# Reordering two sets of tokens ahead of the expert queries in a fused decoder block

### What is the reference?

```python
def decoder_block(x):
    xn = rms_norm(x, norm1_g)
    cb, cc, cu, q, k, v, g_conv, g_attn = split(xn @ w_in)
    y_conv = short_conv_mixer(cb, cc, cu, conv_w, w_out_conv)
    y_attn = diff_attention(rope(q), rope(k), v) @ w_out_attn
    mixed = sigmoid(g_conv) * y_conv + sigmoid(g_attn) * y_attn
    h = x + mixed @ w_o
    h = h + peer_ffn(rms_norm(h, norm2_g), w_q, keys1, keys2, u_tab, v_tab)
    return rms_norm(h, final_norm_g)

def peer_ffn(xn, w_q, keys1, keys2, u_tab, v_tab):
    q = (xn @ w_q).reshape(B, S, 8, 2, 128)             # 8 heads
    s1, s2 = q[..., 0, :] @ keys1.T, q[..., 1, :] @ keys2.T   # 128 keys each
    t1, i1 = top_k(s1, 16)
    t2, i2 = top_k(s2, 16)
    top, ix = top_k(all 256 sums of t1 and t2, 16)
    experts = i1[ix // 16] * 128 + i2[ix % 16]          # of 16384
    gates = softmax(top)
    act = gelu(einsum('btd,bthkd->bthk', xn, u_tab[experts])) * gates
    return einsum('bthk,bthkd->btd', act, v_tab[experts])
```

### Which lines change?

Set 1's attention output, mixing, output projection, transposes and sum of squares now stand ahead of set 0's queries on TensorE; VectorE and ScalarE follow the same order, so that set 0's search comes after set 1's norm. Set 1's sum of squares gets a bank and a column of its own. The queries of a unit go over the weight chunks outside and over the two halves of the features inside; before, the halves were outside.

```diff
@@ -72,6 +72,7 @@
 HT_BANKS = (3, 0)
 Y_BANKS = (2, 6)
 SUM_BANKS = (7, 5)
+H_SUM_BANKS = (7, 2)
 SCORE_BANKS = (4, 0, 5, 1)
 PAIR_ORDER = (3, 2, 1, 0)
 LOADS = chunks("k", [0, 1, 2]) + [(n, i) for i in range(3) for n in "cu"]
@@ -754,7 +755,7 @@
                 act.wait_ge(h_ready, 2 * k + 2)
                 act.activation(junk_a[:, 0:QW], h_sb[:, k], ACT.Square, accum_out=stat[:, k:k + 1]).then_inc(h_sq, 1)
                 act.wait_ge(h_sum, k + 1)
-                act.activation(std[:, 0:1], bank[:, 7, 0:1], ACT.Sqrt, scale=1.0 / D, bias=eps[:, 0:1]).then_inc(h_std, 1)
+                act.activation(std[:, k:k + 1], bank[:, H_SUM_BANKS[k], 0:1], ACT.Sqrt, scale=1.0 / D, bias=eps[:, 0:1]).then_inc(h_std, 1)
 
             def routing(u):
                 act.wait_ge(rs2_ready, u % SETS + 1)
@@ -802,10 +803,10 @@
 
             mixed_turned(0)
             mean_root(0)
-            routing(0)
             mixed_turned(1)
             spread_rows()
             mean_root(1)
+            routing(0)
             routing(1)
             x_rows(0)
             x_rows(1)
@@ -834,13 +835,13 @@
             v.memset(idle_in[:], 0.0).then_inc(idle_set, 1)
             v.memset(eps[:], EPS).then_inc(eps_set, 1)
 
-            def inverse_root(rs, mean, width, ready, count=1):
+            def inverse_root(rs, mean, width, ready, count=1, at=0):
 
 
                 n = rs.shape[-1]
                 own.after(v.tensor_scalar(ms_eps[:, 0:n], mean, 1.0 / width, EPS, ALU.mult, ALU.add))
                 dve.wait_ge(ready, count)
-                own.after(v.reciprocal(rs_0[:, 0:n], std[:, 0:n]))
+                own.after(v.reciprocal(rs_0[:, 0:n], std[:, at:at + n]))
                 own.after(v.scalar_tensor_tensor(rs_t[:, 0:n], rs_0[:, 0:n], -0.5, rs_0[:, 0:n], ALU.mult, ALU.mult))
                 own.after(v.tensor_tensor(rs_t[:, 0:n], rs_t[:, 0:n], ms_eps[:, 0:n], ALU.mult))
                 return v.scalar_tensor_tensor(rs, rs_t[:, 0:n], 1.5, rs_0[:, 0:n], ALU.add, ALU.mult)
@@ -1054,7 +1055,7 @@
             def hidden_root(k):
 
                 dve.wait_ge(h_std, k + 1)
-                inverse_root(rs_2[:, k:k + 1], bank[:, 7, 0:1], D, h_std, k + 1).then_inc(rs2_ready, 1)
+                inverse_root(rs_2[:, k:k + 1], bank[:, H_SUM_BANKS[k], 0:1], D, h_std, k + 1, k).then_inc(rs2_ready, 1)
 
             def gained(k):
 
@@ -1125,7 +1126,6 @@
                 own.after(v.max_index(cidx[:, 0:8], cval[:, 0:8], sums))
                 if u == 0:
                     decode(u, 1, 8)
-                    mix_set(1)
                 own.after(v.match_replace(cand2[:], cval[:, 0:8], sums, LOW))
                 own.after(v.max(cval[:, 8:16], cand2[:]))
                 own.after(v.max_index(cidx[:, 8:16], cval[:, 8:16], cand2[:]))
@@ -1182,10 +1182,11 @@
             hidden_added(0)
             hidden_turned(0)
             hidden_root(0)
-            route(0)
+            mix_set(1)
             hidden_added(1)
             hidden_turned(1)
             hidden_root(1)
+            route(0)
             gained(0)
             gained(1)
             route(1)
@@ -1478,17 +1479,17 @@
 
                 pe.wait_ge(tables_made, PAIR_MADE)
                 pe.wait_ge(h_sq, k + 1)
-                pe.matmul(bank[:, 7, 0:1], pair, stat[:, k:k + 1], start=True, stop=True).then_inc(h_sum, 1)
+                pe.matmul(bank[:, H_SUM_BANKS[k], 0:1], pair, stat[:, k:k + 1], start=True, stop=True).then_inc(h_sum, 1)
 
             def unit_queries(u):
 
                 name, k = f"p{u // SETS}", u % SETS
-                for j in range(2):
-                    pe.wait_ge(hgT_ready, 2 * k + j + 1)
-                    for part in range(CHUNKS):
-                        if j == 0 and k == 0:
-                            pe.wait_ge(*landed(name, part))
-                        w = chunk_in(name, part).rearrange("p (c n) -> p c n", c=2)
+                pe.wait_ge(hgT_ready, 2 * k + 2)
+                for part in range(CHUNKS):
+                    if k == 0:
+                        pe.wait_ge(*landed(name, part))
+                    w = chunk_in(name, part).rearrange("p (c n) -> p c n", c=2)
+                    for j in range(2):
                         last = by_quarter(4, hgT[:, k, j, part], w[:, j], j == 0 and part == 0,
                                           j == 1 and part == CHUNKS - 1)
                 return last
@@ -1530,8 +1531,6 @@
             attn_out(1, 1)
             turn_hidden(0)
             sum_squares(0)
-            unit_queries(0).then_inc(p_first, 1)
-            unit_keys(0)
             attn_out(1, 2)
             attn_out(1, 3).then_inc(w_used, CHUNKS)
 
@@ -1540,10 +1539,13 @@
             pe.matmul(bank[:, 5], last_row[:, 0:P], last_row[:, P:P + 2 * QW], start=True, stop=True).then_inc(last_mm, 1)
             pe.wait_ge(h_ready, 2)
             out_projection(1).then_inc(w_used, CHUNKS)
+            pe.wait_ge(hgT_ready, 2)
             turn_hidden(1)
             sum_squares(1)
+            unit_queries(0).then_inc(p_first, 1)
+            pe.wait_ge(last_out, 1)
+            unit_keys(0)
             unit_queries(1).then_inc(w_used, CHUNKS)
-            pe.wait_ge(last_out, 1)
             unit_keys(1)
             token_rows(0)
             token_rows(1)
```

### What does the profiler show before the change?

How to read it: one execution, slowest core, us unless ns; L and a number is a source line. 1 busy time by engine, 2 the same in 40 slices (tenths; PEclk the granted TensorE clock), 3 DMA queues, 4 the chain that set the end, 5 groups by cost and what they waited for, 6 DMA issues and landing times.

```text
span 400.6 us, 4958 instructions; the slowest of 8 cores (395.1 to 400.6 us)
## 1 busy us (share of the span) xinstructions
PE 258.6 (65%) x1920; PEld 131.1 (33%) x1920; DVE 195.6 (49%) x509; ACT 99.3 (25%) x192; POOL 94.2 (24%) x120
## 2 busy tenths in 40 slices
PE   7999999999998996555978615242441333113444
PEld 3677254563337863212334301111110111001211
DVE  2628864514640024106435099999944344444454
ACT  3666962420446231000112311111000000000302
POOL 3247000000000000001560218171754542320000
PEclk9999999999999999956795965565656555565555
DMA  7999999999999999993899999999999999999992
GB/s 208 312 326 341 329 328 334 323 335 335 342 333 333 338 340 335 330 337 129 249 308 337 341 339 341 334 341 339 328 306 330 338 343 330 337 344 341 323 318 106
DMA packets 19807, 126.80 MB, mean 317 GB/s; under 512 B 2596, under 2 KB 2980, under 8 KB 5448
## 3 DMA queue, kind: packets, MB, share of 16 engines
q0 software_dynamic: 9504, 67.11, 50.0%
q1 hardware_dynamic: 9560, 58.32, 43.7%
q10 hardware_dynamic: 720, 1.05, 0.8%
HBM read 126.22 MB, written 0.26 MB: 316 GB/s over the span
## 4 chain that ended last, share of the span: by engine, by line
DMA 39%; PE 35%; DVE 15%; issue 5%; ACT 3%; POOL 1%; SPq 1%; DVEq 0%; ACTq 0%
DMA uv_first<-in_experts,last_rows 12%; DMA uv_first<-in_experts,expert 10%; DVE junk_d L1151 8%; PE bank L1222 8%; DMA home<-in_weights 8%; PE bank L1441 7%; DMA ring<-in_weights 5%; PE bank L1243 4%; PE bank L1245 4%; PE bank L1244 4%; DMA ring<-in_k_next 4%; PE bank L1238 2%; PE bank L1416 2%; PE bank L1517 1%; POOL uv L513 1%
## 5 line engine op out<-in xcount | busy, mean ns | idle before, releaser
L513 POOL DMA_INDIRECT ring<-in_experts,expert x26 | 29.7, 1144 | 123.2 <-DVE expert L1107 93.8
L1441 PE MATMUL bank<-ring,spread 128*32 128x256 f32 x208 | 24.0, 615 | 44.7 <-DVE spread L1162 44.7
L1222 PE MATMUL bank<-ring,xT_own 128*64 128x512 f32 x192 | 43.6, 598 | 0.0
L1151 DVE CUSTOM_DVE_ANT_0 junk_d<-ring,xd 128x1024 bf16<-128x1024 f32 x26 | 31.8, 1224 | 22.2 <-DMA ring<-in_experts,expert 20.8
L788 ACT ACTIVATE hid<-dots,rs 128x4 f32<-128x4 f32 (+2 forms) x20 | 6.0, 298 | 127.9 <-DVE dots L1151 116.9
L1441 PE MATMUL bank<-home,spread 128*32 128x256 f32 x96 | 11.3, 633 | 27.8 <-DVE spread L1162 27.8
L1441 PEld LDWEIGHTS bank<-ring,spread 128*32 128x32 f32 x208 | 8.6, 164 | 58.4 <-DVE spread L1162 50.2
L1151 DVE CUSTOM_DVE_ANT_0 junk_d<-home,xd 128x1024 bf16<-128x1024 f32 x12 | 14.7, 1225 | 15.9 <-DMA home<-in_experts,expert 15.6
L601 ACT ACTIVATE k_rot<-bank 32x512 f32<-32x512 f32 x32 | 18.9, 590 | 13.2 <-PE bank L1245 9.1
L513 POOL DMA_INDIRECT home<-in_experts,expert x12 | 13.9, 1160 | 33.2 <-PE bank L1441 30.5
L1222 PEld LDWEIGHTS bank<-ring,xT_own 128*64 128x64 f32 x192 | 12.8, 136 | 25.3 <-issue 25.3
(11 more groups left out here) (253 smaller groups left out, 536.0 us busy)
## 6 DMA issues: line engine op xcount, KB each, us to landing
ring<-in_weights SPq DMA_DIRECT2D x40, 1024.0 KB, 21.0
late<-in_weights SPq DMA_DIRECT2D x4, 1024.0 KB, 33.3
home<-in_weights SPq DMA_DIRECT2D x4, 1024.0 KB, 32.3
x_sb<-in_x_tok SPq DMA_DIRECT2D x4, 512.0 KB, 17.7
uv_home<-in_weights SPq DMA_DIRECT2D x2, 1024.0 KB, 25.1
x_g<-in_x_rest SPq DMA_DIRECT2D x3, 512.0 KB, 10.1
ring<-in_k_first ACTq DMA_DIRECT2D x4, 256.0 KB, 9.2
ring<-in_k_next SPq DMA_DIRECT2D x2, 512.0 KB, 14.9
```

The costliest lines, as they stand in the source:

```text
L513: pool.indirect_dma_start(out=dst, out_offset=None, in_=table, in_offset=bass.IndirectOffsetOnAxis(ap=rows, axis=0)).then_inc(landed, 16)
L1151: v.tensor_tensor_reduce(junk_d[:], uv_slot(s)[:, 0:D], xd[:, set_of(s)], 1.0, 0.0, ALU.mult, ALU.add, accum_out=dots[:, s:s + 1]).then_in ...
L1222: last = pe.matmul(bank[half * OWN:(half + 1) * OWN, b], lhs(2 * part + c), w[:, c, half], start=fresh and part == 0 and c == 0, stop=part ...
L1441: last = pe.matmul(bank[at_quarter(g), b, 0:QW], lhs, w[:, g * QW:(g + 1) * QW], start=start, stop=stop)
```

### How fast was the old version?

| what | us |
|---|---|
| median of 3 runs | 403.22 |
| the 3 runs | 401.48, 403.22, 411.73 |
| the profiled execution | 402.46 |
| its span on the slowest core (4) | 400.6 |
| spans of all cores | 395.1 to 400.6 |
| busy: PE, DVE, ACT, POOL | 258.6, 195.6, 99.3, 94.2 |
| bytes moved | 126.80 MB, mean 317 GB/s |

### What was expected?

The prediction took transfers to bound the kernel, with a hole ended by the first expert request. Earlier first expert 1.5 us, vanished set-1 wait 1 us and vector work 0.5 us: 3 us off 403.2, 400.0 us, range 397.0 to 404.0.

### Did it help?

Change in run time: +0.67%.

| | before | after |
|---|---|---|
| median of 30 runs, us | 402.32 | 405.92 |
| lowest of 30 runs, us | 400.7 | 402.21 |
| profiled execution, us | 402.46 | 402.52 |
| spans of the eight cores in it, us | 395.1 to 400.6, mean 397.7 | 393.5 to 400.7, mean 398.8 |
| ratio after / before | | 1.0067, 95% interval 1.0050 to 1.0085 |

The changed kernel is slower by 0.7%, about 2.7 us. In some runs of either kernel a few cores run at a lower clock and the time is some per cent longer; the ratios and the mean spans further down leave these out, the medians do not (without them 401.5 and 404.4). The profiled execution of the changed kernel was one of its quickest and that of the kernel before one of its longer ones, so the ratio is what counts for the size, and the traces for where the time goes.

A forecast was written before the change was run, and what follows sets the result against it.

The forecast's parts named there:

- the bound: Transfers bound the kernel where the change acts; only the moment of the first expert requests and later gathers moves the end.
- that the inserted work fits the wait: TensorE ahead of set 0's queries: 5.4 us of matmuls and some 4 us of handovers fill 166.7 to 176.17 us.
- the full clock in the inserted work: TensorE stays busy through set 1's inserted 96 matmuls, so they run at full clock, 16 in about 0.9 us.
- The opposite way that the prediction named: Clock falls during set 1's handovers: 96 matmuls about 10 us, queries 7 more, first gather 7 later, 408 us; no own chance.
- the gain at the queries: Set 0's queries take 3.5 us at full clock; with quicker transposes and key products the first expert is known 1.5 us earlier.
- what follows the first gather: Set-1 wait before 199.69 us disappears, 2.5 us of issue, perhaps 1 us of transfer; vector work ahead, perhaps 0.5 us.

### Why was the prediction wrong?

It forecast 3 us less, 400.0 us with a range of 397.0 to 404.0. The changed kernel is slower: 1.0067 times the time before (1.0050 to 1.0085), a median of 405.92 us, outside the range.

**The main cause.** Set 1's output projection and norm were put ahead of set 0's queries, and they end later than the query weights land: in the profiled execution of the changed kernel by 0.8 to 4.5 us, on all eight cores. The first expert gather, which ends the hole between the weight transfers and the expert transfers, is asked for 1.7 us later (mean of eight cores 185.10 against 183.40 us), and what follows it makes up only 0.6 us. Of the 1.7 us, 0.9 were there before any moved instruction, so these two executions alone do not settle it. The runs on one chip do. With the reordering alone, and the old query loop, the kernel took 1.009 times the time before. With only the queries, keys and search of set 0 put back ahead of the output projection, and all else of the change kept, it took 0.991 times, and its first gather came 4.15 us earlier (177.13 against 181.28 us).

**Right: the bound.** The prediction said that the transfers bound the end and that only the moment of the first expert requests counts. In four variants on one chip (the new loop alone, the reordering alone, the queries put back ahead of the projection, the projection cut short) the first gather ranged over 4.15 us (177.13 to 181.28) while the time from it to the end stayed within 211.86 to 212.24 us.

**Wrong, and decisive: that the inserted work fits the wait.** The prediction put set 1's work at 5.4 us of matmuls and 4 us of handovers, and took the wait for the last query weights as lasting until 176.17 us, read from core 4. The work was sized well: where TensorE stayed at its full clock it took 9.7 us (core 6: 165.68 to 175.42 us). The wait was not long enough for it on any core. Before the change it lasted 7.2 to 9.4 us from the end of set 0's sum of squares to the landing (mean 8.7), and core 4, from which it was read, had one of the two longest and the latest landing of all. In the changed kernel's execution it was 6.8 to 8.9 us (mean 7.7), because the sum of squares was done 0.9 us later there, which no run explains. So the queries started at 176.54 us on the mean, 2.4 us after the last chunk had landed (174.13 us). Of these, 2.0 us would be there with all the work at the full clock (9.7 less 7.7), and 0.4 us came from the lower clock on two cores.

**Wrong on two cores: the full clock in the inserted work.** The prediction counted on the full clock because the engine stays busy. It held for the inserted work on six of eight cores. On core 4 the work took 11.4 us, with a granted clock of 0.60 and 0.55 over 172 to 176 us, and on core 1 also 11.4 us, with half of the projection at 1.7 us per 16 matmuls. On core 4 the queries started 2.1 us later than the forecast 176.3 us, and 1.7 of the 2.1 us are due to this. Set 0's queries ran at the full clock on six cores and at 0.81 on two. The opposite way that the prediction named, 408 us by a clock lowered throughout, did not come, and the loss needs no low clock in the inserted work: with the reordering alone it took 9.7 us on all eight cores, and the kernel still took 1.009 times the time before.

**Why the loss is larger than the shift of the mean.** The mean span rose by 1.1 us in the two profiled executions, the timed loss is 2.7 us. In timed runs on the second chip the reordering alone raised the mean span of the eight cores by 1.8 us and that of the slowest core by 3.0 us, so the cores lie further apart and the time follows the last of them. Why they lie further apart is open.

**Right on core 4, too large for the others: the gain at the queries.** Forecast were 1.5 us between quicker queries, transposes and keys, read from core 4. On core 4 it was 1.5 us (8.34 against 9.86 us from the start of the queries, or the last chunk before, to the first gather). On the mean of eight cores it was 0.52 us in the queries (3.84 against 4.36) and 0.14 us up to the gather (4.72 against 4.86): most other cores had had less of this stretch at the lower clock before the change, and two ran at 0.81 after it. The loop over chunks could give nothing here, since all chunks had landed before it began. In the old order the same loop was worth far more: alone it took the kernel to 0.9928 (0.9901 to 0.9955), because 16 instead of 40 matmuls stood behind the last chunk and the queries ended 1.87 instead of 4.36 us after it. The prediction did not separate the two halves of the change, and so did not see that the first takes away what the second gives.

**Right in kind, mis-sized: what follows the first gather.** The wait of 2.54 us ahead of the eighth gather on core 4 vanished (0.30 us). Forecast were 1.5 us for that and for vector work that runs ahead, measured 0.6 us (213.70 against 214.27 us from the first gather to the end), and on the second chip 0.2 us between the old order with the new loop and the reordering alone (212.09 and 211.86 us). Single cores of one execution differ by more than that. That issuing rows earlier helps little once the DMA engines are full is the likely reason, not a tested one. The Trainium skill ("DMA: Bandwidth & Descriptors", section "Issuing engines are not separate DMA queues") states that transfers issued from different engines run on the same 16 DMA engines and interleave, as the weights that SyncE asks for and the rows that GpSimd asks for do here. The trace agrees in so far as those engines are full: the DMA share on core 4 of the changed kernel is 0.98 to 1.00 in every stretch of 5 to 20 us from 195 to 380 us.

### What carries over to other kernels?

Work put into a wait should fit the shortest wait among the cores, not that of the core that was slowest in one profile. The wait here was 7.2 to 9.4 us long by core and the work 9.7 us, and in 15 timed runs of the kernel before on the second chip the slowest core was one of seven different ones. So read when the wait begins and ends on each core, compare its length with the work, and add a stretch at the lower clock (1.7 us on two cores here). Ahead of a result that starts the next phase of transfers put only what surely fits: the attention output and mixing of the other set did no harm there (0.991), its output projection did (1.009). And a loop that follows the arrival of chunks pays only while the engine still waits for them: the same edit was worth 0.7% in the old order and nothing measurable in the new one.

### What did the runs show of the hardware?

The granted clock had a third value. In the changed kernel cores 6 and 7 show 0.81 while set 0's queries run, with the reordering alone cores 0 to 5 do, and with set 0's queries put back ahead of set 1's projection only cores 0 and 1. 32 query matmuls took 2.31 us there, where others took 1.93 us at 1.00. Core 5 with the reordering alone:

```profile
175.00:180.00 5.00, 3.78 (x49) 1.99 (x45) 0.72 (x5) 0.86 (x2) 0.00 (x0) 0.81 0.89 303
180.00:185.00 5.00, 4.07 (x58) 1.92 (x50) 4.73 (x27) 0.72 (x2) 1.17 (x1) 0.81 0.22 75
```

0.81 lies between the two levels of 1.2 and 2.4 GHz. The Trainium skill ("TensorE: Matmul & The Clock Gate", section "Seeing it yourself") tells of a peak-current limit that takes a whole die to 13/16 of its pulses, 1.95 GHz, as a third state. The number agrees. That the whole die goes together does not: cores 4 and 5 of the same die ran their queries at 1.00 in the changed kernel, and here the measurement decides. What tripped it no run isolates. It cost a core about 0.7 us in set 0's 64 query matmuls (4.4 against 3.7 us). With the reordering alone that is 0.6 us of the first gather's mean of 181.28 us; it is not the cause of the loss there, since the queries still took no longer (4.2 us) than the 4.36 us from the last chunk to their end in the kernel before.
